# Grouping the eight wide and the eight narrow products of a q, k or up unit instead of interleaving them

### What is the reference?

```python
D_MODEL, SEQ, N_HEADS, D_FF = 1024, 256, 16, 4096
y = rmsnorm(x, norm_mix)
q, k, v = split(y @ w_in, 3)                    # w_in: 1024 x 3072
p = softmax(q @ k.T * 64 ** -0.5 + bias[distance], causal)   # per head
h = x + (p @ v) @ w_out                         # w_out: 1024 x 1024
u = rmsnorm(h, norm_mlp)
h = h + square(relu(u @ mlp_up)) @ mlp_down     # 1024 x 4096, 4096 x 1024
out = rmsnorm(h, final_norm)
```

### What does the change do?

The loop over the eight row blocks is split in two: all eight wide products are issued first, and then all eight narrow ones. The operands, the bank, the accumulation and the instruction that signals the end of the unit stay the same. `up_first` and the v units are not touched.

```diff
                 own = slice(i * P, (i + 1) * P)
                 for k in range(KB):
                     mm(dst[:], wh[:, k, own], yT[:, k, :, :], start=(k == 0), stop=False, skip_group_check=True)
+                for k in range(KB):
                     last = mm(dst[:, 0:T], wl[:, k, own], yT[:, k, HI, :], start=False, stop=(k == KB - 1),
                               skip_group_check=True)
                 return last
```

### Where does the old version spend its time?

One profiled execution on the slowest core, in us unless ns is written; L12 is line 12 of the kernel. 1 busy time (PEld: TensorE's weight loads), 2 busy tenths in 40 slices (PEclk: granted clock), 3 DMA queues, 4 the chain that ended last, 5 costly groups with the idle time before them and its releaser, 6 DMA issues.

```text
span 321.0 us, 5025 instructions
## 1 busy us (share of the span) xinstructions
PE 307.3 (96%) x1734; PEld 261.7 (82%) x1734; DVE 205.7 (64%) x366; ACT 160.8 (50%) x293; POOL 6.5 (2%) x14
## 2 busy tenths in 40 slices
PE   5699999999999999989999999999999999999992
PEld 2588899898998888988888888888888888888881
DVE  3786675665666667968656854765585477548454
ACT  2584644734834736626543644464364446445322
POOL 2001000000000000000000000000000000000000
PEclk9999999999999999999999999999999999999998
DMA  6999763463454372545665657465655746530003
GB/s 182 358 308 350 264 198 131 131 196 131 135 192 131 133 233 83 208 136 178 184 225 168 225 140 242 150 193 191 190 201 143 249 149 215 158 131 0 0 2 131
DMA packets 36589, 55.90 MB, mean 174 GB/s; under 512 B 1073, under 2 KB 29905, under 8 KB 36578
## 3 DMA queue, kind: packets, MB, share of 16 engines
q1 hardware_dynamic: 35586, 52.50, 50.6%
q0 software_dynamic: 992, 3.25, 3.4%
HBM read 54.67 MB, written 1.07 MB: 174 GB/s over the span
## 4 chain that ended last, share of the span: by engine, by line
PE 89%; DVE 4%; ACT 3%; DMA 2%; issue 1%; SPq 0%; DVEq 0%; ACTq 0%
PE bank L338 31%; PE bank L287 27%; PE bank L288 14%; PE bank L267 3%; PE bank L268 2%; PE bank L269 2%; DMA raw<-in_a_w_in_dram 2%; DVE w_lo L668 2%; PE bank L376 1%; PE bank L306 1%; PE bank L377 1%; PE bank L322 1%; PE bank L321 1%; PE bank L299 1%; PE bank L320 1%; PE bank L297 1%
## 5 line engine op out<-in xcount | busy, mean ns | idle before, releaser
L668 DVE TENSOR_TENSOR w_lo<-raw,w_hi 128x1024 fp32r<-128x1024 f32 x96 | 115.6, 1221 | 63.1 <-ACT w_hi L490 59.8
L287 PE MATMUL bank<-yT,w_hi 128*128 128x512 f32 x368 | 132.0, 400 | 0.0
L490 ACT CAST w_hi<-raw 128x1024 fp32r<-128x1024 f32 x95 | 97.6, 1047 | 53.8 <-PE bank L338 52.9
L288 PE MATMUL bank<-yT,w_lo 128*128 128x256 f32 x368 | 103.2, 280 | 0.0
L287 PEld LDWEIGHTS bank<-yT,w_hi 128*128 128x128 f32 x368 | 69.1, 188 | 16.9 <-DVE w_lo L668 0.6
L338 PE MATMUL bank<-w_hi,hT 128*128 128x512 f32 x256 | 71.8, 390 | 0.0
L288 PEld LDWEIGHTS bank<-yT,w_lo 128*128 128x128 f32 x368 | 69.5, 189 | 0.5
L338 PEld LDWEIGHTS bank<-w_hi,hT 128*128 128x128 f32 x256 | 47.0, 188 | 9.7
L338 PE MATMUL bank<-w_lo,hT 128*128 128x512 f32 x128 | 40.2, 390 | 0.0
L338 PEld LDWEIGHTS bank<-w_lo,hT 128*128 128x128 f32 x128 | 24.0, 188 | 5.2
L551 ACT COPY part<-bank 128x256 f32<-128x256 f32 x30 | 11.2, 373 | 23.3 <-PE bank L288 23.3
(11 more groups left out here) (73 smaller groups left out, 261.5 us busy)
## 6 DMA issues: line engine op xcount, KB each, us to landing
raw<-in_mlp_up_dram SPq DMA_DIRECT2D x16, 1024.0 KB, 5.5
raw<-in_mlp_down_dram SPq DMA_DIRECT2D x16, 1024.0 KB, 4.9
raw<-in_a_w_in_dram SPq DMA_DIRECT2D x11, 1024.0 KB, 6.7
raw<-in_a_w_out_dram SPq DMA_DIRECT2D x4, 1024.0 KB, 5.9
bias_sb<-bias_by_distance POOLq DMA_DIRECT2D x4, 512.0 KB, 5.2
h_sb<-in_x_dram SPq DMA_DIRECT2D x2, 512.0 KB, 5.3
raw<-in_a_w_in_dram SPq DMA_DIRECT2D x2, 512.0 KB, 7.4
out_dram<-y_sb SPq DMA_DIRECT2D x4, 256.0 KB, 2.2
```

Source lines behind the costliest of these rows:

```text
L287: mm(dst[:], wh[:, k, own], yT[:, k, :, :], start=(k == 0), stop=False, skip_group_check=True)
L288: last = mm(dst[:, 0:T], wl[:, k, own], yT[:, k, HI, :], start=False, stop=(k == KB - 1), skip_group_check=True)
L490: nc.scalar.copy(w_hi[:, slot, part_of], raw[:, slot, part_of]).then_inc(hi_done, 1)
L668: v.tensor_tensor(w_lo[:, slot, own], raw[:, slot, own], f32(w_hi[:, slot, own]), ALU.subtract).then_inc(lo_done, 1)
```

### What were the times without the change?

| what | before |
|---|---|
| median of 3 runs | 322.79 us |
| profiled execution | 322.73 us |
| its span | 321.0 us |
| PE busy | 307.3 us (96%) |
| DVE busy | 205.7 us (64%) |
| ACT busy | 160.8 us (50%) |
| mean granted TensorE clock | 0.996 |
| chain that ended last: PE | 89% |
| of it L338, L287, L288 | 31%, 27%, 14% |

### What happened to the run time?

New time over old: 0.9962, so close to no change.

The kernel takes 321.46 us, the median of 5 runs (321.41 to 322.19), against 323.14 us for the kernel before in 5 runs beside it (322.67 to 323.25; 322.79 us in its first three runs). The ratio is 0.9962, with a 95% interval of 0.9947 to 0.9977: faster by 0.4%, or about 1.2 us of 322.8. The two medians themselves lie 1.68 us apart, which is at the edge of that interval; against the first three runs of before it is 1.33 us. The forecast was 320.9 us with a range of 319.8 to 323.3.

A forecast was written before the change was run, and what follows sets the result against it. The prediction took TensorE as the bound; pairs 0.007 us shorter over 46 units would save about 2.2 us, giving 320.6 us, discounted to about 1.9 us saved and 320.9 us, with a range of 319.8 to 323.3 us.

The forecast's parts named there:

- TensorE as the bound: At the wide products: no idle time before them, so a unit's saving in issue time goes almost whole into the end.
- A pair 0.007 us shorter in a row of its kind: In the changed units: a wide and a narrow product take 0.346 us grouped by width, against 0.353 interleaved.
- The doubt that a wide product with `yT` as its moving operand might be slower by nature: In the changed units: part of the wide product's 0.24 us may belong to its operands; saving discounted to about 1.9 us.
- The 13 down products: Last down products: 13 wide ones in a row, taken as into one bank, take 2.94 us, 0.226 each.
- That sum for all 46 units: Over seven pairs in each of 46 units, the shorter pair was to save about 2.2 us.
- the up unit of the forecast: An up unit of the kernel before: six interleaved pairs take 2.12 us from start to start, 0.353 each.
- The slower side: In the changed units: wide stays 0.24 us, narrow rises from 0.117 to 0.120, giving 323.9 us; chance 0.15 for slower by over 0.2%.

### Why was the prediction right on the direction and too high on the saving?

**What caused the measured gain.** It is that wide and narrow products no longer alternate one by one. In the MLP's loop one step (16 products of each kind in the up units and 24 wide down products) took 11.106 us interleaved and takes 11.027 grouped. Without any excess it would be 40 x 0.22667 + 16 x 0.120 = 10.987 us; the 0.22667 is what each product takes where all are wide, and the 0.120 is that of narrow products in a row in a v unit. So alternation cost 0.120 us a step, and 0.040 is left. It is the alternation of size that did it: with both kinds made 512 columns wide, the interleaved and the grouped order take the same 12.693 us a step; with the weights of both kinds taken from the one tile `w_hi`, but still of two sizes, the step stays at 11.107 us. A change of size is here also a change of the columns written and of the part of `yT` that is read; no run parts these.

**TensorE as the bound: right.** The forecast said that what a unit saves goes almost whole into the end. From the first q unit to the last product the time fell by 1.48 us, 1.22 in the MLP and 0.26 in the attention, with no new waits: those that the profile shows in that stretch are 1.1 us for `yT` and 0.3 us for `o_sb`, before and after.

**A pair 0.007 us shorter in a row of its kind: right for the first up unit of a step.** That unit fell from 2.81 to 2.77 us, near the forecast 0.05. The doubt that a wide product with `yT` as its moving operand might be slower by nature did not come true: eight of them took 155.83 - 154.01 = 1.82 us, 0.227 each, as in the down products. (The 13 down products that the forecast took as products into one bank go by turns into two banks at a time, as `accumulate` in the kernel has it; the eight of a unit do go into one, at the same pace.)

**That sum for all 46 units: wrong, and this is the step that was mis-sized.** The forecast took seven pairs at 0.007 us, 0.05 us, for each of 46 units, which gave 2.2 us, and took that down to 1.9 as the likeliest; the stretch from the first q unit on brought 1.48, for two reasons. First, the attention with its 16 q and k units brought 0.26 us, where 0.05 each would be 0.8. Interleaving does not always cost: in five of the 16 before, the pairs already ran at the short time, and grouping brought these nothing. This is PE's timeline of such a unit of the kernel before, from its second pair on:

```profile
65.19 0.40 PE L287 MATMUL bank<-yT,w_hi 128*128 128x512 f32 x1
65.43 0.28 PE L288 MATMUL bank<-yT,w_lo 128*128 128x256 f32 x1
...
67.28 0.39 PE L287 MATMUL bank<-yT,w_hi 128*128 128x512 f32 x1
67.51 0.28 PE L288 MATMUL bank<-yT,w_lo 128*128 128x256 f32 x1
```

Six pairs take 67.28 - 65.19 = 2.09 us, 0.348 each, where the up unit of the forecast had 2.12 us for six; the whole unit takes 2.86 us before and after. The forecast read one unit and gave its rhythm to all. Second, wide products that follow narrow ones are slower at first, also when grouped: the eight wide products of a step's second unit take 158.62 - 156.78 = 1.84 us against 1.82 for the first unit's. That takes part of the second unit's gain: the two units of a step brought 0.08 us together, where 0.05 each would be 0.10, and the MLP 1.22 us, where its 30 units would be 1.5. The down products behind the second unit have the same slow start, 160.50 - 159.57 = 0.93 us for the first four where four at 0.2267 would take 0.91. They had it before too (160.74 - 159.81 = 0.93), so it takes nothing from the saving; but with the second unit's it makes up the 0.040 us that is left in each step.

**The rest of the gap lies ahead of the units.** The profiled run's first q unit began 0.20 us later than before, and so the span fell by 1.2 us. In the profiles of six kernels, these two and the four others, it began anywhere from 21.08 to 22.30 us, on the whole later the later the first weight piece had landed: ScalarE began to round that piece at 7.83 us in the earliest and at 9.05 in the latest. The three kernels in which the wide and the narrow products have loops of their own have the latest starts (21.77, 21.92 and 22.30 us), but one profile of each does not say whether that is chance or whether the order has a part in it.

**The slower side.** The forecast gave 0.15 to a wide product that keeps its 0.24 us while the narrow one rises to 0.120. The narrow one did rise to about 0.119 (156.78 - 155.83 = 0.95 for eight), but the wide one fell to 0.227.

**A pair by formula.** In the Trainium skill, the page "TensorE: Matmul & The Clock Gate", section "Back-to-back issue gap", gives N / 2.4 + 2.5 ns as the gap of a warm matmul taken by itself, which is 216 ns for 512 columns and 109 for 256. By an estimate from these figures a pair would take 0.325 us in either order. The trace differs: 227 and 120 ns in rows of one kind, and 0.353 us for most interleaved pairs, at a granted clock of 1.00, the level of 2.4 GHz. The measurement decides.

### What carries over to other kernels?

Where TensorE is the bound and matmuls of two widths alternate one by one, compare the start-to-start time of a pair with that of each width in a run of its own, in several stretches and not in one; the difference times the pairs that really show it is what another order can bring. Small groups are enough: with groups of two the step was 11.013 us, with groups of eight 11.027. Include the wide products behind a run of narrow ones in the sum, in both orders: here they took 0.02 us more than in a row of their own, which took back part of the second unit's gain.

### What did the runs show of the hardware that was not expected?

- The cost of changing size is not a fixed price per change. A step has 16 changes from wide to narrow when interleaved, 8 in groups of two, 2 in groups of eight; the excess over 10.987 us is 0.120, 0.027 and 0.040 us, so 0.007, 0.003 and 0.020 us a change.
- The same interleaved instructions ran in two rhythms in one execution, 0.348 us a pair in five of the 16 q and k units and 0.353 in the up units. What puts a unit into one or the other, and what inside TensorE makes the excess, stays open: no run here took it apart.
